# Prompt attention by head pairs: scores on row halves, values as stationary operand on column halves, weighted probabilities, and a feature-major gate z

## The diff under test

Units become pairs: 64 units, one for each of eight pairs of heads, each branch and row tile. The two heads' queries and keys lie on partitions 0 to 63 and 64 to 127, and two score matmuls of 64 rows take the place of the zero-padded ones, so that the padded copies that GpSimd made are gone. The keys are stored negated; VectorE adds a positive mask and takes the row minimum in one instruction, and ScalarE takes the exponential with scale -1. GpSimd multiplies the probabilities with gate and reciprocal row sum before they are transposed; ScalarE copies the first head's transposes out of PSUM and VectorE the second's. The value matmuls have the 64-column values as stationary operand and up to 512 transposed probabilities as moving operand, one head on each half of a PSUM bank; the selected, window and compressed branches are summed there, feature-major, and VectorE multiplies the sum with z into the operand of the output projection. The gate z is projected feature-major with Silu on ScalarE, behind the compressor and its scores instead of ahead of them; the branch gates are projected straight behind keys and values, and queries behind the key transposes. The row products and the transposes at the end are gone. The core of the diff (the removed unit loops are in the listing above):

```diff
-UNITS = [(g2, i, br, c) for c in range(2) for g2 in range(2) for i in range(TP // P) for br in range(2)]
+UNITS = [(m, br, i) for m in range(8) for br in range(2) for i in range(TP // P)]
+ROW_BLOCKS = 13
...
+        posm = at(188, TP)
+        prob = at(20, 3 * 2 * TP).rearrange("p (c g n) -> p c g n", c=3, g=2)
+        probT = [at(k, 2 * ROW_BLOCKS * P).rearrange("p (g j n) -> p g j n", g=2, j=ROW_BLOCKS) for k in (77, 64)]
+        pc = at(66, 4 * 512).rearrange("p (i n) -> p i n", i=4)
+        pcT = at(179, NKV * TP).rearrange("p (g t) -> p g t", g=NKV)
...
+            for u, (m, br, i) in enumerate(UNITS):
+                n = (i + 1) * P
+                pool.wait_ge(p_w, u + 1)
                 for g2 in range(2):
+                    part, head = prob[:, u % 3, g2, 0:n], m // GRP * 8 + g2 * GRP + m % GRP
+                    last = pool.tensor_scalar(part, part, ust[:, 2, u % 4, g2:g2 + 1], gates[:, i, head, 1 + br:2 + br], ALU.mult, ALU.mult)
+                last.then_inc(p_wt, 1)
...
+                    act.activation(zT[:, m, 0:HALF], bank[2 * r][:, 0:HALF], ACT.Silu)
+                    act.activation(zT[:, m, HALF:TP], bank[2 * r + 1][:, 0:TP - HALF], ACT.Silu)
+                    act.activation(zts[:, m], bank[2 * r + 1][:, TP - HALF:HALF], ACT.Silu).then_inc(zz_ev, 1)
...
+            for u in range(len(UNITS) + 2):
+                if u >= 2:
+                    v = u - 2
+                    i = UNITS[v][2]
+                    act.wait_ge(p_tp, v + 1)
+                    act.copy(probT[v // 4 % 2][:, 0, i:4 * i + 1:3], bank[4][:, 0:(i + 1) * P].rearrange("p (j n) -> p j n", n=P)
+                             ).then_inc(p_te_a, 1)
+                if u < len(UNITS):
+                    n = (UNITS[u][2] + 1) * P
+                    if u >= 3:
+                        act.wait_ge(p_tp, u - 2)
+                    for g2 in range(2):
+                        act.wait_ge(p_mx, 2 * u + g2 + 1)
+                        act.activation(prob[:, u % 3, g2, 0:n], bank[2 * (u % 2) + g2][:, 0:n], ACT.Exp, scale=-1.0,
+                                       bias=ust[:, 0, u % 4, g2:g2 + 1], accum_out=ust[:, 1, u % 4, g2:g2 + 1]).then_inc(p_ex, 1)
+                if 1 <= u <= 4:
+                    act.wait_ge(ct_ps, u)
+                    act.copy(pcT[:, :, (u - 1) * P:u * P], bank[7][:, :].rearrange("p (g n) -> p g n", g=NKV)).then_inc(ct_ev, 1)
...
+            def row_maxima(u):
+                n = (UNITS[u][2] + 1) * P
+                dve.wait_ge(p_sc, u + 1)
+                for g2 in range(2):
+                    if g2 and u:
+                        reciprocals(u - 1)
+                    s_ = bank[2 * (u % 2) + g2][:, 0:n]
+                    dve.tensor_tensor_reduce(out=s_, in0=s_, in1=posm[:, TP - n:TP], scale=1.0, scalar=BIG, op0=ALU.add, op1=ALU.min,
+                                             accum_out=ust[:, 0, u % 4, g2:g2 + 1]).then_inc(p_mx, 1)
+            def reciprocals(u):
+                dve.wait_ge(p_ex, 2 * u + 2)
+                dve.reciprocal(ust[:, 2, u % 4], ust[:, 1, u % 4]).then_inc(p_w, 1)
+            def turned_out(u):
+                i = UNITS[u][2]
+                dve.wait_ge(p_tp, u + 1)
+                dve.tensor_copy(probT[u // 4 % 2][:, 1, i:4 * i + 1:3], bank[5][:, 0:(i + 1) * P].rearrange("p (j n) -> p j n", n=P)
+                                ).then_inc(p_te_v, 1)
+            def gated_out(m):
+                dve.wait_ge(p_pv, m + 1)
+                dve.tensor_tensor(oT[:, m, 0:TP], bank[6 + m % 2][:, :], zT[:, m], ALU.mult).then_inc(p_out, 1)
+            for u in range(len(UNITS) + 2):
+                if u < len(UNITS):
+                    row_maxima(u)
+                elif u == len(UNITS):
+                    reciprocals(u - 1)
+                if u >= 2:
+                    turned_out(u - 2)
+                if u >= 14 and u % 8 == 6:
+                    gated_out((u - 14) // 8)
+            gated_out(7)
...
-                    def scores(u):
-                        g2, i, br, c = UNITS[u]
-                        if u % 16 == 0:
-                            pe.wait_ge(qs_ready, it * 4 + (gp * 8 + 2 * c + 2))
-                        if u >= 3:
-                            pe.wait_ge(u_ex, g0 + (u - 2))
-                        n = (i + 1) * P
-                        pe.matmul(bank[u % 3][:, 0:n], qs[c][:, g2, i * P:(i + 1) * P], ktp[:, br, gp, 0:n],
-                                  start=True, stop=True).then_inc(u_sc, 1)
...
+            feature_product(0, 160, free_for_gate, zz_ps)
+            feature_product(1, 192, lambda r: pe.wait_ge(zz_ev, r + 1), zz_ps)
...
+            def pair_scores(u):
+                m, br, i = UNITS[u]
+                n = (i + 1) * P
+                if u < 2:
+                    pe.wait_ge(zz_ev, 5 + u)
+                else:
+                    pe.wait_ge(p_ex, 2 * u - 2)
+                for g2 in range(2):
+                    h = slice(g2 * HD, (g2 + 1) * HD)
+                    last = pe.matmul(bank[2 * (u % 2) + g2][:, 0:n], qT[h, m, i * P:(i + 1) * P], ktp[h, br, m // GRP, 0:n],
+                                     start=True, stop=True)
+                last.then_inc(p_sc, 1)
...
+            def turn_compressed(i):
                 pe.wait_ge(cs_sc, i + 1)
+                if i:
+                    pe.wait_ge(ct_ev, i)
+                else:
+                    pe.wait_ge(zz_ev, 8)
                 for g in range(NKV):
+                    last = pe.transpose(bank[7][:, g * P:(g + 1) * P], pc[:, i, g * P:(g + 1) * P], ident)
                 last.then_inc(ct_ps, 1)
...
+            def turn_pair(u):
+                i = UNITS[u][2]
+                pe.wait_ge(p_wt, u + 1)
+                if u:
+                    pe.wait_ge(p_te_a, u)
+                    pe.wait_ge(p_te_v, u)
+                else:
+                    pe.wait_ge(zz_ev, 7)
+                for g2 in range(2):
+                    for k in range(i + 1):
+                        last = pe.transpose(bank[4 + g2][:, k * P:(k + 1) * P], prob[:, u % 3, g2, k * P:(k + 1) * P], ident)
+                last.then_inc(p_tp, 1)
+            def side_of(m, g2):
+                return bank[6 + m % 2][g2 * HD:(g2 + 1) * HD]
+            def values_of(grp, k):
+                m, br = divmod(grp, 2)
+                if k == 0:
+                    pe.wait_ge(p_te_a, 4 * grp + 4)
+                    pe.wait_ge(p_te_v, 4 * grp + 4)
+                    if br == 0:
+                        if m == 0:
+                            pe.wait_ge(zz_ev, 8)
+                        elif m == 1:
+                            pe.wait_ge(ct_ev, 4)
+                        else:
+                            pe.wait_ge(p_out, m - 1)
+                for g2 in range(2):
+                    col = (3 + 2 * br) * 256 + (m // GRP * 2 + g2) * HD
+                    pe.matmul(side_of(m, g2)[:, k * P:TP], kvr[:, k, col:col + HD],
+                              probT[grp % 2][:, g2, 4 * k:3 * k + 4].rearrange("p j n -> p (j n)"),
+                              start=br == 0 and k == 0, stop=False)
+            def compressed_values_of(m):
+                gp, r = divmod(m, GRP)
+                if m == 0:
+                    pe.wait_ge(ct_ev, 4)
+                    pe.wait_ge(vrep_in, 64)
+                rows = slice(32 * r, 32 * r + PCN)
+                for g2 in range(2):
+                    g = gp * 2 + g2
+                    last = pe.matmul(side_of(m, g2), vrep[rows, g * HD:(g + 1) * HD], pcT[rows, g], start=False, stop=True)
+                last.then_inc(p_pv, 1)
+            pair_scores(0)
+            pair_scores(1)
+            for u in range(len(UNITS)):
+                if u + 2 < len(UNITS):
+                    pair_scores(u + 2)
+                if u < 4:
+                    turn_compressed(u)
+                turn_pair(u)
+                if u >= 4:
+                    values_of(u // 4 - 1, u % 4)
+                    if u % 8 == 3:
+                        compressed_values_of(u // 8 - 1)
+            for k in range(4):
+                values_of(len(UNITS) // 4 - 1, k)
+            compressed_values_of(7)
```

More of the change, by code:

```diff
@@ L189, in build_program @@
         vcp = at(192, 256)
[L190 to L201, removed]
+        vrep = at(187, 256)
+        posm = at(188, TP)
[3 more added lines that the diff above has]
+        pcT = at(179, NKV * TP).rearrange("p (g t) -> p g t", g=NKV)
+        cst = at(61, 4 * 64).rearrange("p (i n) -> p i n", i=4)
+        ust = at(205.75, 24).rearrange("p (a c g) -> p a c g", a=3, g=2)
         oT = at(106, KT * TOK).rearrange("p (m t) -> p m t", m=8)
@@ L315, in build_program @@
         ct_ev = sem("ct_ev")
[L316 to L327, removed]
+        mask_in = sem("mask_in")
+        cs_ev = sem("cs_ev")
+        p_sc = sem("p_sc")
+        p_mx = sem("p_mx")
+        p_ex = sem("p_ex")
+        p_w = sem("p_w")
+        p_wt = sem("p_wt")
+        p_tp = sem("p_tp")
+        p_te_a = sem("p_te_a")
```

(154 more changed lines are left out.)

169 lines of the change are left out of this document (34 added, 135 removed).

## The computation

```python
def nsa_project(x, w_in):
    h = x @ w_in
    q, kv, gates, z = ...            # 16x64, 6 streams x 4x64, sigmoid of 16x3, 1024
def nsa_attend(q, gates, ...):
    p_cmp = masked_softmax(q @ kc * scale, ended blocks)   # 31 compressed keys
    o_cmp = p_cmp @ vc
    # with 512 tokens there are 8 blocks, fewer than the 16 selected: all are kept
    o_sel = masked_softmax(q @ k_sel * scale, causal) @ v_sel
    o_win = masked_softmax(q @ k_win * scale, causal, 512 back) @ v_win
    return gates[..., 0:1] * o_cmp + gates[..., 1:2] * o_sel + gates[..., 2:3] * o_win
def nsa_output(o, z, w_out):
    return (o * silu(z)) @ w_out
```

## Where the time went without the edit

| | before |
|---|---|
| time, median of 3 (lowest to highest) | 1754.58 us (1753.44 to 1756.29) |
| profiled execution: its time, span in the profile | 1753.04 us, 1751.1 us |
| TensorE matmul busy | 1607.4 us (92%) |
| VectorE / ScalarE / GpSimd busy | 887.6 / 497.0 / 209.0 us |
| chain that ended last | PE 83%, DVE 5%, DMA and its queues 8% |

### Profiler output for the unedited kernel

How to read it: one execution, slowest core, us unless ns; L and a number is a source line. 1 busy time by engine, 2 the same in 40 slices (tenths; PEclk the granted TensorE clock), 3 DMA queues, 4 the chain that set the end, 5 groups by cost and what they waited for, 6 DMA issues and landing times.

```text
span 1751.1 us, 24457 instructions
## 1 busy us (share of the span) xinstructions
PE 1607.4 (92%) x7181; PEld 1067.9 (61%) x7181; DVE 887.6 (51%) x1948; ACT 497.0 (28%) x1081; POOL 209.0 (12%) x354
## 2 busy tenths in 40 slices
PE   4889299999999998999989999997999979999897
PEld 3656166666666666753443366376787847777753
DVE  0699278878878823220440010017777754454325
ACT  0234044443434432120000000023666632333200
POOL 2511111111121200000000000002000023232100
PEclk9999699999999998999989999988999999999879
DMA  9755656676658509211002256103000045554501
GB/s 144 147 89 200 160 84 87 96 105 101 92 95 112 90 5 293 73 49 36 12 7 60 65 152 128 33 3 100 1 1 2 1 147 176 175 183 143 142 36 42
DMA packets 172647, 160.55 MB, mean 92 GB/s; under 512 B 55670, under 2 KB 150265, under 8 KB 172345
## 3 DMA queue, kind: packets, MB, share of 16 engines
q1 hardware_dynamic: 153654, 118.74, 30.2%
q0 software_dynamic: 17024, 34.69, 10.0%
q10 hardware_dynamic: 1864, 5.90, 1.0%
HBM read 152.41 MB, written 16.38 MB: 96 GB/s over the span
## 4 chain that ended last, share of the span: by engine, by line
PE 83%; DVE 5%; SPq 4%; DMA 4%; issue 2%; ACT 1%; POOLq 0%; POOL 0%; DVEq 0%; ACTq 0%
PE bank L1438 19%; PE bank L1510 11%; PE bank L402 9%; PE bank L1792 5%; PE bank L1727 4%; PE bank L1751 4%; PE bank L1626 4%; PE bank L1582 3%; PE bank L1870 3%; PE bank L1599 3%; PE bank L1836 3%; PE bank L1481 3%; DMA arena<-in_cmp_b_dram 2%; PE bank L1741 2%; SPq L484 2%
## 5 line engine op out<-in xcount | busy, mean ns | idle before, releaser
L1438 PE MATMUL bank<-arena 128*128 128x288 f32 x1536 | 404.5, 414 | 23.2 <-DMA arena<-in_conv_w_in_dram 16.6
L1438 PEld LDWEIGHTS bank<-arena 128*128 128x128 f32 x1536 | 287.4, 194 | 94.1 <-issue 12.4
L1108 DVE SCALAR_TENSOR_TENSOR arena<-arena 128x512 f32<-128x512 f32 x464 | 322.8, 763 | 0.0
L1510 PE MATMUL bank<-arena 128*128 128x508 f32 x512 | 238.9, 589 | 0.0
L402 PE MATMUL bank<-arena 128*128 128x512 f32 (+2 forms) x400 | 167.3, 565 | 3.3 <-DVE arena L1185 1.1
L816 ACT COPY arena<-bank 128x512 f32<-128x512 f32 x128 | 74.8, 585 | 288.5 <-PE bank L1481 288.5
L1510 PEld LDWEIGHTS bank<-arena 128*128 128x128 f32 x512 | 97.3, 190 | 74.5 <-issue 61.3
L726 POOL DMA_DIRECT2D arena<-in_cache_kv_dram x136 | 81.4, 599 | 455.8 <-issue 455.8
L402 PEld LDWEIGHTS bank<-arena 128*128 128x128 f32 (+1 forms) x400 | 73.3, 208 | 79.6 <-issue 73.7
L1481 PEld LDWEIGHTS bank<-arena 128*128 128x128 f32 x512 | 64.0, 142 | 90.6 <-issue 56.2
L1481 PE MATMUL bank<-arena 128*128 128x128 f32 x512 | 77.4, 274 | 32.4 <-ACT arena L844 32.4
(11 more groups left out here) (228 smaller groups left out, 1925.8 us busy)
## 6 DMA issues: line engine op xcount, KB each, us to landing
arena<-in_cache_kv_dram POOLq DMA_DIRECT2D x264, 128.0 KB, 4.5
arena<-in_cache_kv_dram SPq DMA_DIRECT2D x248, 128.0 KB, 2.6
arena<-in_conv_w_in_dram SPq DMA_DIRECT2D x48, 512.0 KB, 9.6
arena<-in_nsa_w_in_dram SPq DMA_DIRECT2D x64, 128.0 KB, 2.3
arena<-in_cache_win_dram SPq DMA_DIRECT2D x16, 512.0 KB, 4.6
out_dram<-in_cache_win_dram SPq DMA_DIRECT2D x1, 8064.0 KB
arena<-in_nsa_w_in_dram SPq DMA_DIRECT2D x24, 256.0 KB, 2.6
arena<-in_conv_w_out_dram SPq DMA_DIRECT2D x2, 2048.0 KB, 8.6
```

The lines of the kernel that those rows point to most:

```text
L1108: taps.append(ch.mark(dve.scalar_tensor_tensor(part, src, w, part, ALU.mult, ALU.add)))
L1438: last = pe.matmul(bank[pair + h][:, 0:HALF], weights[:, k], xT[:, k, h * HALF:(h + 1) * HALF], start=k == 0, stop=k == KT - 1)
L1510: last = pe.matmul(h, wc[:, s, j, q], x4[:, :, j:j + NC], start=(q == 0 and j == 0), stop=(q == STEPS - 1 and j == 1))
```

## Expected

TensorE was taken to set the time around the change; 26 us from attention, 20 from the compressed softmax, and row products and transposes shrinking from some 8 to about 1 summed to -53 us: 1700 us, range 1660 to 1738.

## Timing with the edit

Faster: a run takes 4.0% less time than it did.

The changed kernel took 1684.65 us (median of 4, 1681.59 to 1685.79) against 1755.43 us: a ratio of 0.9596, 95% interval 0.9583 to 0.961, or 70.8 us less.

A forecast was written before the change was run, and what follows sets the result against it.

The forecast's parts named there:

- the overlap that the forecast rested on: Prompt attention: two heads' scores overlap on row halves, values on column halves; TensorE about 1.8 us a pair, without overlap 2.76.
- the 2.3 us of a pair: Selected and window attention: time per pair with latencies in the loop; 147 us for 64 pairs, stage 165 against 190.5.
- the latency through GpSimd: Between exponential and transpose: two weighting multiplies a pair, up to 1.8 us by the 1464 ns of a 512-wide multiply-like operation.
- TensorE's 1.8 us: Pair units: TensorE's own need per pair if the two heads' matmuls overlap, about 1.8 us.
- The compressed stage: Compressed softmax's own stage, 21.5 us with TensorE busy 14, goes mostly under the gate projection: 20 us gained.
- its 18 us for the compressed values, the start and the drain: Attention stage: about 18 us added to the pairs' 147, making 165 us.
- The end: After the attention: row products with the gate and transposes back, some 8 us, shrink to about 1.
- The way to a slower kernel that was named: Pairs: TensorE waits for GpSimd, loses its clock; 3.5 us a pair, stage 242, kernel about 1780 us; slower given 0.06.

## Looking back

### Why the prediction was right, and where its terms were off

The forecast was 1700 us, in a range of 1660 to 1738; 1684.65 us was measured. The direction and the overlap that the forecast rested on held, and the gain was 70.8 us where 53 were expected. The profiled span shrank by 68.0 us: 39.4 in the prompt's selected and window attention with its end, 33.7 ahead of it, less 5.2 in the parts around them. That the time of a pair came out as forecast is luck, as two of its terms were wrong in opposite ways.

- **The main cause.** The two heads of a pair run at once on halves of TensorE's array, scores on row halves and values on column halves. With both heads' scores put on one row half the kernel took 1714.1 us, with both heads' values on one column half 1705.64 us, with both 1748.83 us: without the overlap 64 of the 71 us are lost. That is more than the 39.4 us that the attention gained, because pairs that do not overlap are slower than the single units before them (12.76 us for four pairs against 11.04 for the same work in eight units). Two 512-wide score matmuls of 64 rows took 1.13 us on two halves and 1.98 us on one. The forecast read this from matmuls of the kernel before that used 64 columns each, by their busy time of 0.163 us a record against a mean record of 0.405; the row halves, for which it had no row, did the same. The reading was loose, since records of full-array matmuls overlap in part too (0.333 us busy against a mean of 0.417 for scores of the same 256 columns before); the fair comparison, 0.163 with 0.333 us, gives the same answer. The Trainium skill's page "TensorE: Matmul & The Clock Gate" (Part 3, packing small matmuls) says that matmuls at different tile positions run concurrently in the same array; these runs agree, with 1.13 against 1.98 us.
- **The step that missed: how the 2.3 us of a pair come about.** For a pair (two heads, one branch, one row tile) the forecast gave TensorE 1.8 us and let the latency through GpSimd, which weights the probabilities between exponential and transpose, lift it to 2.3. Measured were 2.26 us a pair (9.05 us for four), but TensorE itself needs 2.14 of them and waits for 0.12. With GpSimd's multiplies cut to one column a pair still took 2.16 us and the kernel 1677.14 us, only 7.5 less. GpSimd's 512-wide multiply takes 768 ns, where the forecast took 1464 ns from another operation as its bound. Two errors of opposite sign, 0.34 us too little for TensorE and some 0.4 us too much for the wait, met in a right number.
- **What TensorE's 1.8 us left out.** Every change between 64-row, full and 64-column matmuls costs about 0.15 us: the last group's four value pairs in one go took 2.30 us, other groups' four, spread between scores and transposes, 2.76, with three more changes (0.46 / 3). Twelve changes in a group of four pairs make an estimate of 1.8 us of its 9.05, or 29 us over 16 groups. The units before had no such change, as all of their matmuls used the full array, and their transposes show none of this extra time (four took 0.43 us from start to start, where four now take 0.59). The estimate of 1.8 us fits the 1.72 us by which the pairs without overlap are slower than the units before (12.76 against 11.04 us); no run kept the overlap and took the changes away.
- **The compressed stage.** A gain of 20 us was forecast from hiding the compressed softmax under the projection of z; the stage took 23.0 us before, and 13.15 us of VectorE now lie under a TensorE that is busy throughout. The stage's matmuls moved beside the pairs, where its transposes take 3.1 us and its values 8.6 us of TensorE, so that some 11 us of the 23.0 are gained in the end. With z projected ahead again TensorE waited for 14.12 us and the samples began 11.6 us later, which fits, though the whole kernel lost only 7.6 us. The forecast had the values in its 18 us for the compressed values, the start and the drain, which came to 15.5 (160.3 us from the first score to the last value product, less 16 groups of 9.05).
- **What was not counted.** The forecast took nothing for the projections. The feature-major z takes 62.2 us where the token-major one took 67.4, the branch gates 15.0 in place of 18.0, and with shorter joins this part gains 10.7 us beside the compressed stage. Most of what the sum lacked is here. The token-major z changed the array's shape twice in each of its 16 steps, and the feature-major one keeps a single shape: at 0.15 us a change that is an estimate of 4.8 of the 5.2 us, not tested by a run.
- **The end.** Some 8 us of row products and transposes were to shrink to 1: 8.5 us became the 1.3 us between the last value product and the samples. Selected and window attention with its end took 201.0 us and takes 161.6; the forecast had 198.5 and 166.
- **The way to a slower kernel that was named** (TensorE waiting for GpSimd, losing its clock, 3.5 us a pair) did not come: the granted clock is 1.00, the level of 2.4 GHz, in the steady state of the pairs, where TensorE is busy for 127 of 134 us; in the 14.4 us of their start, with TensorE busy for 11.3, it was 0.88.

### What to carry to other kernels

Two matmuls that each use half of the array's rows or columns, issued back to back, cost hardly more than one (1.06 against 0.91 us at 512 columns), and this can be read ahead from a trace that has such pairs, by their time from start to start against that of one full-array matmul of the same width (0.58 against 0.48 us at 256 columns in the kernel before). But count each change of the array's shape as time of its own, and keep matmuls of one shape together where buffers allow. A right sum does not vouch for its terms: cutting the suspected engine's work to almost nothing showed in one run that it was not the pace-maker. And a short softmax between two TensorE stages is worth a reordering (7.6 us here), so that a projection that needs nothing from it lies over it.

### What the runs showed of the hardware that was not expected

- A change of the array's shape has a price: 0.15 us, from the four value pairs in one go and spread (2.30 and 2.76 us). The transposes of a pair, two to eight of them, took 0.37, 0.59, 0.80 and 1.02 us, a slope of 0.108 us each and a constant of 0.15. In the kernel before, among matmuls of one shape, one to four transposes took 0.11, 0.22, 0.33 and 0.43 us: the same slope and no constant. The Trainium skill's page "TensorEngine Tiling (Array Packing)", section Key Properties, says that changing the tiling mode drains TensorE; the trace agrees, with these 0.15 us at a change. That the drain, and not something else at the change, is the cause was not tested apart.
- VectorE's add with a running minimum over 512 PSUM columns is followed by a read of the accumulator of 142 ns; apart from that read it costs as much as the plain maximum did, 490 and 491 ns on average for 128 to 512 columns and 689 ns at 512 in both kernels, and it takes in the addition of the mask, which was an instruction of its own before.
- GpSimd's multiply by two per-row scalars took 768 ns at 512 columns and 447 ns at 128, about half of what its two-operand operation took at 512 (1464 ns).
